# The rows of a decay matrix by transposes of a repeated column instead of a product of ones with a diagonal matrix

### Which function is being tuned?

```python
gc = jnp.cumsum(chunk(g), axis=-1)
...
decay = jnp.exp(jnp.where(lower_incl, gc[..., :, None] - gc[..., None, :], NEG_INF))
L = jnp.where(strict, jnp.einsum("bhncd,bhnsd->bhncs", k_beta, k) * decay, 0.0)
T = lax.linalg.triangular_solve(eye + L, eye, left_side=True, lower=True)
...
intra = jnp.einsum("bhncd,bhnsd->bhncs", q, k) * decay
```

### Which lines change?

The product of ones and the diagonal matrix is replaced by four transposes, each of one column of logs that is repeated along the free axis to 128 columns. A transpose writes the row onto every partition, and the mask product of the same chunk follows it directly. VectorE's multiplication that built the diagonal matrix is gone, with its semaphores. The durations from which the fixed order is computed are edited to fit. The sums of squares in the two output norms get separate buffers, and their waits count by the order of the steps.

```diff
-           (("dec", g, h), 1.08, [("A", 1.)]),
+           (("dec", g, h), .65, [("A", 1.)]),
...
-    out = [(("k_t", g, h), .43, [("A", .7), ("A", .2)]), (("k_g", g, h), 0, [("D", .1), ("D", .6)]),
+    out = [(("k_t", g, h), .43, [("A", .7), ("A", .2)]), (("k_g", g, h), 0, [("D", .1)]),
...
-           + [(("q_t",), .43, [("A", .7), ("A", .2), ("D", .1), ("D", .6), ("A", .1)]), (("q_dec",), 1.08, [("A", 1.)]),
+           + [(("q_t",), .43, [("A", .7), ("A", .2), ("D", .1), ("A", .1)]), (("q_dec",), .65, [("A", 1.)]),
...
+        on_squares = probs[:, 0:HALF], q_tmp[:, :]
...
-            def decay_sum(step, dst, diag, mask):
+            def decay_sum(step, dst, logs, mask):
                 wait_free(pe, *step)
-                mm(dst, ones, diag, start=True, stop=True)
                 for c in range(4):
-                    op = mm(dst[:, P * c:P * (c + 1)], bf[:, 0, :], bf[:, mask, :], start=False, stop=True,
-                            skip_group_check=True)
+                    cols = dst[:, P * c:P * (c + 1)]
+                    mm(cols, logs[:, c:c + 1].to_broadcast([P, P]), ident, start=(c == 0), stop=True, is_transpose=True,
+                       skip_group_check=True)
+                    op = mm(cols, bf[:, 0, :], bf[:, mask, :], start=False, stop=True, skip_group_check=True)
                 signal(op, *step)
 
             def dec(g, h):
-                pe.wait_ge(sem["g_diag"], nth("dec", g, h))
-                decay_sum(("dec", g, h), bank("U%d" % h), tmT[:, h, :, :].rearrange("p c n -> p (c n)"), 2)
+                pe.wait_ge(sem["g_gu"], nth("dec", g, h))
+                decay_sum(("dec", g, h), bank("U%d" % h), gu[:, g, h, 0, :], 2)
...
             def k_g(g, h):
...
-                dve.wait_ge(sem["g_gu"], n)
-                tt_(tmT[:, h, :, :], rep(ident, 4), bc(gu[:, g, h, 0, :], P), ALU.mult).then_inc(sem["g_diag"], 1)
...
             def q_t():
...
-                dve.wait_ge(sem["q_aq"], 1)
-                tt_(tmT[:, 0, :, :], rep(ident, 4), bc(q_sc[:, 2, :], P), ALU.mult).then_inc(sem["q_diag"], 1)
...
             def onorm(which):
...
-                nc.vector.tensor_reduce(o_sc[:, 3 * i, 0:heads], by_width(probs[:, halves[i]], width), AX.X, ALU.add
+                nc.vector.tensor_reduce(o_sc[:, 3 * i, 0:heads], by_width(on_squares[i], width), AX.X, ALU.add
```

More of the change, by code:

```diff
@@ L428 @@
 gs_done beta_done negs_step negs_done conv_done silu_t silu_min silu_sig silu_done kf7_done
-g_ss g_ln g_gu g_eu g_diag g_m0 g_t0 gq_conv q_ss q_ln q_aq q_eaq q_diag
+g_ss g_ln g_gu g_eu g_m0 g_t0 gq_conv q_ss q_ln q_aq q_eaq
 fq_copied fq_sq fq_ss fq_ln fq_r fq_scaled fq_done fk_sq fk_ln fk_r fk_done
@@ L956, in q_dec @@
             def q_dec():
-                pe.wait_ge(sem["q_diag"], 1)
-                decay_sum(("q_dec",), bank("U0"), tmT[:, 0, :, :].rearrange("p c n -> p (c n)"), 3)
+                pe.wait_ge(sem["q_aq"], 1)
+                decay_sum(("q_dec",), bank("U0"), q_sc[:, 2, :], 3)
             def kq():
@@ L1056, in mixT_ @@
             def mixT_(i):
-                pe.wait_ge(sem["on_done"], i + 1)
+                pe.wait_ge(sem["on_done"], nth("onorm", "fg"[i]))
                 turn4(("mixT", i), bank(bank_of(("mixT", i))), lambda c: mixed[:, HALF * i + P * c:HALF * i + P * (c + 1)])
@@ L1360, in onorm @@
                     act.wait_ge(*emptied("iv"))
-                go(probs[:, halves[i]], mixed[:, halves[i]], ACT.Square).then_inc(sem["on_sq"], 1)
+                go(on_squares[i], mixed[:, halves[i]], ACT.Square).then_inc(sem["on_sq"], 1)
                 heads, width = ((FH, FD), (GH, GD))[i]
-                rsqrt(*(o_sc[:, 3 * i + j, 0:heads] for j in range(3)), 1.0 / width, "on_ss", "on_ln", "on_r", i + 1)
+                rsqrt(*(o_sc[:, 3 * i + j, 0:heads] for j in range(3)), 1.0 / width, "on_ss", "on_ln", "on_r", nth("onorm", which))
             def mixT_(i):
@@ L1732, in onorm @@
                 gain = vec[:, (V_FO, V_GON)[i]:(V_FO, V_GON)[i] + width]
-                dve.wait_ge(sem["on_sq"], i + 1)
-                nc.vector.tensor_reduce(o_sc[:, 3 * i, 0:heads], by_width(probs[:, halves[i]], width), AX.X, ALU.add
+                n = nth("onorm", which)
+                dve.wait_ge(sem["on_sq"], n)
+                nc.vector.tensor_reduce(o_sc[:, 3 * i, 0:heads], by_width(on_squares[i], width), AX.X, ALU.add
                                         ).then_inc(sem["on_ss"], 1)
-                dve.wait_ge(sem["on_r"], i + 1)
+                dve.wait_ge(sem["on_r"], n)
                 tt_(o, o, bc(o_sc[:, 3 * i + 2, 0:heads], width), ALU.mult).then_inc(sem["on_scaled"], 1)
-                dve.wait_ge(sem["on_scaled"], i + 1)
+                dve.wait_ge(sem["on_scaled"], n)
                 tt_(o, o, rep(gain, heads), ALU.mult).then_inc(sem["on_gained" if i else "on_done"], 1)
```

### Where does the old version spend its time?

How to read it: one execution, slowest core, us unless ns; L and a number is a source line. 1 busy time by engine, 2 the same in 40 slices (tenths; PEclk the granted TensorE clock), 3 DMA queues, 4 the chain that set the end, 5 groups by cost and what they waited for, 6 DMA issues and landing times.

```text
span 653.0 us, 8371 instructions; the slowest of 8 cores (640.8 to 653.0 us)
## 1 busy us (share of the span) xinstructions
PE 596.3 (91%) x3294; PEld 474.2 (73%) x3302; DVE 391.9 (60%) x562; ACT 221.2 (34%) x443; POOL 142.9 (22%) x89
## 2 busy tenths in 40 slices
PE   1869798999999999999999999998999878899986
PEld 0527687888888888887998889878654446677765
DVE  4765768665565463566566643453342346998995
ACT  3126341341422533224243321232421434543430
POOL 5530424520220022021200200200000004446662
PEclk9979899899999999999999999997999988999999
DMA  7331500000120001010101200209909957899600
GB/s 220 96 133 69 162 32 33 2 33 2 32 65 1 2 33 66 1 33 32 33 1 33 81 19 1 96 2 278 334 0 321 334 245 246 297 325 306 243 0 33
DMA packets 9783, 69.80 MB, mean 107 GB/s; under 512 B 1136, under 2 KB 1392, under 8 KB 6800
## 3 DMA queue, kind: packets, MB, share of 16 engines
q1 hardware_dynamic: 9744, 69.26, 31.4%
HBM read 68.73 MB, written 0.52 MB: 106 GB/s over the span
## 4 chain that ended last, share of the span: by engine, by line
PE 77%; DVE 13%; DMA 4%; issue 2%; POOL 2%; ACT 1%; SPq 0%; DVEq 0%; POOLq 0%; ACTq 0%
PE ps L842 25%; PE ps L813 15%; DVE part_lo L1810 8%; PE ps L1143 6%; PE ps L807 6%; PE ps L1048 4%; DMA x_raw<-xt 3%; PE ps L1023 2%; PE ps L1007 2%; PE ps L863 2%; PE ps L1035 2%; PE ps L1067 2%; PE ps L901 1%; PE ps L944 1%; PE ps L857 1%
## 5 line engine op out<-in xcount | busy, mean ns | idle before, releaser
L842 PE MATMUL ps<-x_hi,w_hi 128*128 128x512 f32 x256 | 110.9, 433 | 2.9 <-POOL w_lo L759 2.9
L1810 DVE TENSOR_TENSOR part_lo<-block,part_hi 128x1024 fp32r<-128x1024 f32 x64 | 94.9, 1534 | 16.3 <-ACT part_hi L1427 9.6
L842 PE MATMUL ps<-x_hi,w_lo 128*128 128x512 f32 x256 | 102.0, 399 | 0.0
L842 PE MATMUL ps<-x_lo,w_hi 128*128 128x512 f32 x256 | 101.6, 397 | 0.0
L795 POOL TENSOR_SCALAR part_hi<-block 128x1024 fp32r<-128x1024 f32 x32 | 55.7, 1763 | 166.3 <-PE ps L1133 128.0
L757 POOL TENSOR_SCALAR w_hi<-wraw 128x1024 fp32r<-128x1024 f32 x16 | 18.2, 1140 | 275.7 <-DMA wraw<-wstream 144.0
L842 PEld LDWEIGHTS ps<-x_hi,w_hi 128*128 128x128 f32 x256 | 49.4, 193 | 11.2 <-POOL w_lo L759 3.1
L842 PEld LDWEIGHTS ps<-x_hi,w_lo 128*128 128x128 f32 x256 | 48.9, 191 | 11.2
L842 PEld LDWEIGHTS ps<-x_lo,w_hi 128*128 128x128 f32 x256 | 49.4, 193 | 7.7 <-issue 0.5
L1171 ACT COPY tmT<-ps 128x512 f32<-128x512 f32 x40 | 23.4, 584 | 92.0 <-PE ps L807 91.8
L813 PEld LDWEIGHTS ps<-lt_t,tmT 128*128 128x128 f32 x384 | 47.4, 192 | 4.6 <-DVE lt_t L1626 2.6
(11 more groups left out here) (275 smaller groups left out, 1081.4 us busy)
## 6 DMA issues: line engine op xcount, KB each, us to landing
block<-wblocks SPq DMA_DIRECT2D x22, 2048.0 KB, 10.4
wraw<-wstream SPq DMA_DIRECT2D x28, 512.0 KB, 3.4
x_raw<-xt SPq DMA_DIRECT2D x8, 512.0 KB, 5.4
x_sq<-memtok SPq DMA_DIRECT2D x2, 512.0 KB, 6.7
memT<-memx SPq DMA_DIRECT2D x1, 1024.0 KB, 7.1
cst<-consts SPq DMA_DIRECT2D x1, 708.0 KB, 11.9
x_own<-x_mine SPq DMA_DIRECT2D x1, 512.0 KB, 10.9
out<-sq_t SPq DMA_DIRECT2D x2, 256.0 KB, 2.0
```

Source lines behind the costliest of these rows:

```text
L842: op = mm(bank(bank_of(last)), w[:, k, :], r[:, k, halves[h]], start=(k == 0 and a == 0), stop=(k == KT - 1 and a == 2))
L1810: tt_(part_lo[SLOT[B_FF + n // QUARTERS]][:, n % QUARTERS, :], raw_part(n), part_hi[:, n % HI_SLOTS, :].bitcast(F32), ALU.subtract).then_i ...
```

### How long did it take before?

| | |
|---|---|
| time, median of 3 runs | 655.68 us (651.78 to 657.12) |
| span of the profiled execution, slowest core (core 2) | 653.0 us |
| spans of the eight cores | 640.8 to 653.0 us |
| TensorE (PE) busy | 596.3 us, 91% |
| VectorE (DVE) busy | 391.9 us, 60% |
| ScalarE (ACT) busy | 221.2 us, 34% |
| the chain that ended last | PE 77%, DVE 13%, DMA 4% |

### What did the forecast say?

TensorE was taken to set the pace where the change acts; nine steps saving 0.43 us each bring 3.9 us to the end, VectorE's 7.1 us stay hidden and the reshuffle has no sign: 651.8 us, range 646.5 to 657.

### Faster or slower?

The kernel now needs 1.2% more time.

The changed kernel took 663.72 us (median of 4 runs, 662.97 to 664.17), the kernel before 656.40 us beside it: ratio 1.0118, with a 95% interval of 1.0075 to 1.0161. It is slower by 1.2%. Runs in which one die was slower than the other at a lower granted clock are left out of all ratios and of the medians of the later runs. The profiled execution took 663.64 us, with a span of 661.9 us on core 2, the same core as before (653.0 us).

A forecast was written before the change was run, and what follows sets the result against it.

The forecast's parts named there:

- The count of the operations: In the nine decay steps, four transposes replace the product, saving about 0.43 us of TensorE each, 3.9 us in all.
- The strongest objection: In the decay steps, alternating transposes and bf16 products wait for each other: about 2 us per step, kernel about 664 us.
- the one on the order: Behind the units, edited durations reshuffle all engines' static order, which may add or take a few us; sign not read.

### Why was the prediction wrong?

The forecast was 651.8 us with a range of 646.5 to 657; the kernel took 663.72 us, 1.2% more than before.

The count of the operations was right. Four transposes in place of the product were to save 0.43 us per decay step and 3.9 us in all; they saved 0.41 us and 3.7 us. With the new operations in the order of the kernel before, the time was 654.35 us, ratio 0.9943, so the saving reaches the end. That kernel has the separate buffers of the norms too, so they don't cost the time.

The strongest objection was wrong too: the alternating transposes and bf16 products were to wait for each other, at 2 us per step. A step takes 0.67 us. That this objection gave about 664 us, near the measured 663.72, is a coincidence. That float32 transposes are cheap is also in the Trainium skill ("TensorE: Matmul & The Clock Gate", section "Terms"), which calls the transpose mode four times faster for float32. The trace shows a factor of two: four transposes of 128 x 128 take 0.44 us, four products of that size 0.89 us.

The step that failed is the one on the order. The prediction said that the edited durations reshuffle the static order, that this may cost or bring a few us in the less filled stretch behind the units, and then put its term at zero. It is the largest term of the result: about 10 us between the two orders with the old product, about 11.5 us with the new operations. The main cause is the new order of the steps behind the last projection: with the old product put back and only the new order kept, the kernel took 668.17 us, ratio 1.0156, and with the changed kernel's own operations and only the steps behind the last projection in the old order it took 654.48 us, ratio 0.9942. In the profiled executions that stretch took 114.8 us in the changed kernel and 102.7 us with the old order of the same steps (110.2 and 99.1 us as medians of the eight cores). Of the 12.1 us, 4.2 are more idle time of TensorE and 7.9 are the same products at a lower granted clock (0.86 against 0.95). Some of the waits in the new order are followed by products at half speed, four memory products taking 3.75 us instead of 1.88. About 2.7 of the 7.9 us are something else, a stretch of 16 us at a granted clock of 0.82 that follows no wait and whose cause stays open; with the old product in the new order the slowest core had no such stretch, and it took 114.4 us all the same.

What in that order does it: the products for the memory's keys and values, work that depends on little and can stand anywhere, were moved ahead of the output projection and of the cross-attention's queries. There they push the output projection back (485.2 us instead of 475.3 with the old order), one of them waits 2.9 us for a copy that stands late in ScalarE's order, and later nothing is left to fill the wait for the softmax, 4.8 us instead of 1.3. Moving only these products to the early places in the old order brought the loss back (664.5 us, ratio 1.0147). The way back is less clean: putting them late in the new order helped only when the casts of MLP weights were put late as well (666.2 us without, ratio 1.0161; 658.6 us with, ratio 1.0033, interval 0.9978 to 1.0088), because ScalarE otherwise waited 12.9 us for a weight block with the queries behind it. So about half of the loss is given back by these two kinds of steps; the rest lies in the order of the other steps from the last projection to the first half of the output projection, with the clock that follows their waits, and was not taken apart further.

The rule that picks the order may explain how 0.43 us can do this, though no run isolates it: the function takes, among steps that can start soon, the one of highest rank, by times from a table, so a changed duration can shift all later choices. Its table loads the memory and the first weight block one after the other, in 2.95 and 5.9 us; in the trace of the changed kernel they took 13.8 us, from the issue at 435.7 us to the landing at 449.5 us, and the memory's first product waited 0.8 us for the block.

That the profile of before showed a busy share of 91% hid this: the full stretch (99.62 of 100 us) was where the change acted, and the stretch behind it, where TensorE was busy for 90.2 of 101.6 us (439.9 to 541.5 us), was where the reordering acted.

### What carries over to other kernels?

When a change edits the durations that a static scheduler works from, two changes are made, and they are to be timed apart: the new operations in the old order, and the old operations in the new order. An order that was good once is worth keeping fixed, above all in a stretch with dependent steps and few fillers, where a filler that runs early is missing later. Moving a single step to fill one wait may move the wait elsewhere, so such an edit is judged by the whole stretch and not by the wait that it closed.

### What was unexpected in the hardware?

More idle time of TensorE came with about as much or more time in the products themselves. Between two orders of the same steps, with the slowest cores compared, 4.2 us more idle time stand beside 7.9 us more in the products, 2.7 of them in the stretch at a granted clock of 0.82; by the medians of the eight cores, idle time is about 6 of 11 us.

That stretch showed a third level of the granted clock, 0.81 to 0.82, between 0.50 and 1.00: all eight cores of one execution of the changed kernel had it for 4 to 16 us, on core 2 after 11 us in which TensorE had not waited. What brings it is open.

And equal waits did not always cost the same. In one execution of the kernel with the old order behind the projections, the cross-attention's output projection followed a chain of the same waits (1.3, 1.4 and 0.7 us) on cores 4 and 7. It took 7.13 us at a granted clock of 1.00 on core 4 and 9.62 us at 0.74 on core 7, with the same steps in the same order; no run here shows what decides it. As the slowest core sets the time, it can count on one core alone.
